# One more seven-product part in the last layer's down product, and slab sums and roundings moved

### What is the reference?

```python
def conv_ffn(x, w_up, conv_w, conv_b, w_down):          # first block, two layers
    u = causal_depthwise_conv(x @ w_up.astype(x.dtype), conv_w, conv_b)
    g, val = jnp.split(u, [FFN_DIM], axis=-1)
    return (jax.nn.gelu(g) * val) @ w_down.astype(x.dtype)
...
    hf = rms_norm_2(x, g_ffn)                            # second block, end of hybrid_layer
    x = x + jnp.square(jax.nn.relu(hf @ w_up)) @ w_down
    return x
```

### What does the change do?

The last layer gets a third seven-product part (chunks 16 to 23) and only chunks 24 to 31 stay plain, so each half of output chunk 7 is a sum over 8 chunks, not 16. The sums and the spread of the final norm's first half move from inside the second half's product to behind it. Slab sums beside the up products run one slab or two further ahead, and are left out at the chunks right before a part's products; inside the products they follow a table, `SUMS_AHEAD`. On ScalarE in the second block, the rounding of an even chunk, and of a part's last chunk, moves ahead of the wait for the next scaled chunk.

```diff
-MIXED = (((0, 8), (8, 16), (16, 24), (24, 32)), ((0, 8), (8, 16), (16, 32)))
+MIXED = (((0, 8), (8, 16), (16, 24), (24, 32)),) * 2
+SUMS_AHEAD = ({"a11": 3, "s2": 3, "s3": 3}, {"a11": 2, "s1": 2})
@@ tensor, last_product (its group and waits follow: part 3, chunk 24 + k)
-                specs = mat("w_down_2", 1, P * 7, 32)[16:32]
-                for k in range(16):
+                specs = mat("w_down_2", 1, P * 7, 32)[24:32]
+                for k in range(8):
@@ tensor, the end
             last_product(0, {})
-            last_product(1, {4: lambda: last_sums(0), 8: lambda: last_spread(0)})
+            last_product(1, {})
+            last_sums(0)
             wait_bank(1)
             stay_busy(4)
+            last_spread(0)
             last_sums(1)
@@ scalar, hybrid
+                        if part and c == c0 + 2:
+                            A.wait_ge(product, (("down2", L, part - 1, 1), "a22", 1))
+                        if behind is not None and (behind % 2 == 0 and behind < plain or c0 == c):
+                            split2(behind)
+                            behind = None
                         A.wait_ge(scaled, ("up2", L, c))
...
-                        if part and c == c0 + 2:
-                            A.wait_ge(product, (("down2", L, part - 1, 1), "a22", 1))
                         if behind is not None:
                             split2(behind)
                         behind = c
-                        if c == 31 or (c == c1 - 1 and c1 < 32):
+                        if c == 31:
                             split2(c)
-                            behind = None
@@ vector, group_sums
-                    sums_for((key, f))
+                    if f in SUMS_AHEAD[g]:
+                        sums_for((key, f), SUMS_AHEAD[g][f])
@@ vector, network
-                                sums_for(("up", L, c, 0), 3)
+                                if c not in (8, 16):
+                                    sums_for(("up", L, c, 0), 5)
...
-                        sums_for(("up", L, c, 1), 4)
+                        sums_for(("up", L, c, 1), 5)
@@ vector, hybrid
-                        if not (part and c == c0):
-                            sums_for(("up2", L, c), 4)
+                        if not (part and c == c0) and (c < c1 - 1 or c1 == 32):
+                            sums_for(("up2", L, c), 5)
```

More of the change, by code:

```diff
@@ L1116, in last_product @@
                 bank, cols = last_banks[half], slice(256 * half, 256 * half + 256)
-                group = ("down2", 1, 2, 7)
-                specs = mat("w_down_2", 1, P * 7, 32)[16:32]
-                for k in range(16):
+                group = ("down2", 1, 3, 7)
+                specs = mat("w_down_2", 1, P * 7, 32)[24:32]
+                for k in range(8):
                     if k in between:
@@ L1128, in last_product @@
                     T.wait_ge(w_low, slab)
-                    T.wait_ge(low, ("hid2", 1, 16 + k))
+                    T.wait_ge(low, ("hid2", 1, 24 + k))
                     if k == 0:
@@ L1134, in last_product @@
                     pe.matmul(o, wh, rl[:, cols], start=False, stop=False)
-                    last = pe.matmul(o, wl, rh[:, cols], start=False, stop=(k == 15))
+                    last = pe.matmul(o, wl, rh[:, cols], start=False, stop=(k == 7))
                 last.then_inc(*product.tick(group + (half,)))
@@ L1906, in last_residuals @@
                 for o in range(7):
-                    event = ("down2", 1, 2, o)
+                    event = ("down2", 1, 3, o)
                     V.wait_ge(product, event)
@@ L2575, in vector @@
                 cols = slice(256 * half, 256 * half + 256)
-                V.wait_ge(product, ("down2", 1, 2, 7, half))
+                V.wait_ge(product, ("down2", 1, 3, 7, half))
                 V.wait_ge(resid, last_sum[7])
```

### What did one profiled run look like?

One profiled execution on the slowest core, in us unless ns is written; L12 is line 12 of the kernel. 1 busy time (PEld: TensorE's weight loads), 2 busy tenths in 40 slices (PEclk: granted clock), 3 DMA queues, 4 the chain that ended last, 5 costly groups with the idle time before them and its releaser, 6 DMA issues.

```text
span 2778.6 us, 36086 instructions
## 1 busy us (share of the span) xinstructions
PE 2744.0 (99%) x14289; PEld 2301.3 (83%) x14289; DVE 1631.2 (59%) x2620; ACT 1310.5 (47%) x1913; POOL 1403.0 (50%) x599
## 2 busy tenths in 40 slices
PE   9999999999999999999999999999999999999999
PEld 8876888988888888887778888888877778888887
DVE  4676666655676685547666446763466674476312
ACT  4665434334864343334774343443345844444331
POOL 3222474744554656443455447666434564466642
PEclk9999999999999999999999999999999999999999
DMA  4222323232232323232222332233222223323331
GB/s 154 92 69 84 99 97 101 99 91 76 91 122 91 107 76 122 69 99 90 71 76 84 99 122 99 72 103 121 76 92 77 62 91 95 117 76 107 114 99 54
DMA packets 75896, 259.49 MB, mean 93 GB/s; under 512 B 9984, under 2 KB 12032, under 8 KB 75728
## 3 DMA queue, kind: packets, MB, share of 16 engines
q1 hardware_dynamic: 74432, 256.13, 28.6%
q10 hardware_dynamic: 1296, 1.05, 0.1%
HBM read 254.95 MB, written 2.13 MB: 93 GB/s over the span
## 4 chain that ended last, share of the span: by engine, by line
PE 90%; DVE 5%; ACT 2%; issue 1%; DMA 1%; POOL 1%; SPq 0%; DVEq 0%; ACTq 0%
PE ps L571 23%; PE ps L572 23%; PE ps L573 23%; PE ps L837 3%; PE ps L839 3%; PE ps L838 3%; PE ps L647 2%; DVE pt L1838 2%; PE ps L678 2%; PE ps L661 1%; PE ps L704 1%; PE ps L705 1%; PE ps L706 1%; ACT w_hi L1188 1%; POOL w_lo L2602 1%
## 5 line engine op out<-in xcount | busy, mean ns | idle before, releaser
L2602 POOL TENSOR_TENSOR w_lo<-raw,w_hi 128x1024 fp32r<-128x1024 f32 x325 | 797.0, 2454 | 932.4 <-ACT w_hi L1188 932.2
L571 PE MATMUL ps<-xs,w_hi 128*128 128x512 f32 x2176 | 859.6, 395 | 1.6 <-DVE xs L1784 1.6
L572 PE MATMUL ps<-xs,w_hi 128*128 128x512 f32 x2176 | 847.3, 389 | 0.0
L573 PE MATMUL ps<-xs,w_lo 128*128 128x512 f32 x2176 | 847.1, 389 | 0.0
L1188 ACT ACTIVATE w_hi<-raw 128x1024 fp32r<-128x1024 f32 x326 | 343.4, 1055 | 485.7 <-PE ps L573 395.3
L571 PEld LDWEIGHTS ps<-xs,w_hi 128*128 128x128 f32 x2176 | 408.5, 188 | 95.4 <-issue 7.8
L572 PEld LDWEIGHTS ps<-xs,w_hi 128*128 128x128 f32 x2176 | 408.6, 188 | 86.8 <-issue 3.8
L573 PEld LDWEIGHTS ps<-xs,w_lo 128*128 128x128 f32 x2176 | 408.4, 188 | 85.8
L2602 POOL TENSOR_TENSOR w_lo<-pbuf,w_hi 128x1024 fp32r<-128x1024 f32 x126 | 316.1, 2511 | 311.7 <-ACT w_hi L1188 311.7
L837 PE MATMUL ps<-hid,w_hi 128*128 128x256 f32 x1008 | 288.0, 286 | 16.6 <-POOL w_lo L2602 9.9
L571 PE MATMUL ps<-hid,w_hi 128*128 128x512 f32 x724 | 284.5, 393 | 1.7 <-DVE hid L1777 1.7
(11 more groups left out here) (273 smaller groups left out, 3922.3 us busy)
## 6 DMA issues: line engine op xcount, KB each, us to landing
raw<-in_weights SPq DMA_DIRECT2D x333, 512.0 KB, 3.5
pbuf<-in_weights SPq DMA_DIRECT2D x137, 512.0 KB, 3.6
btab<-in_rel SPq DMA_DIRECT2D x8, 256.0 KB, 3.8
hT<-in_x SPq DMA_DIRECT2D x3, 512.0 KB, 7.0
btab<-in_heads SPq DMA_DIRECT2D x6, 256.0 KB, 3.9
tmp<-in_heads SPq DMA_DIRECT2D x6, 256.0 KB, 3.9
out<-tmp SPq DMA_DIRECT2D x8, 128.0 KB, 1.9
out<-tmp ACTq DMA_DIRECT2D x8, 128.0 KB, 1.9
```

The source lines that it names most:

```text
L571: pe.matmul(banks[bank][:], wh, rh, start=(k == 0), stop=False)
L572: pe.matmul(banks[bank][:], wh, rl, start=False, stop=False)
L573: last = pe.matmul(banks[bank][:], wl, rh, start=False, stop=(k == len(specs) - 1))
L2602: gp.tensor_tensor(w_lo[:, n % NPAIR, :], whole(n), w_hi[:, n % NPAIR, :].bitcast(F32), ALU.subtract).then_inc(*w_low.tick(n))
```

### What were the times without the change?

| what | before |
|---|---|
| median of 3 runs | 2780.11 us |
| profiled execution: time, span | 2780.4 us, 2778.6 us |
| TensorE matmul busy | 2744.0 us (99%), 14289 matmuls |
| VectorE busy | 1631.2 us (59%) |
| ScalarE busy | 1310.5 us (47%) |
| GpSimd busy | 1403.0 us (50%) |
| TensorE's share of the chain that ended last | 90% |
| share of the slab sums (line 1838) in that chain | 2% |

### What did the forecast say?

The prediction took TensorE to bound the kernel nearly everywhere. It summed +2 us for the third part and -6 us for the moved work to -4 us, hence 2776 us, 8 times in 10 within 2769 to 2783 us.

### What happened to the run time?

Change in run time: +0.3%.

The changed kernel takes 2788.71 us (median of 7 runs, 2788.56 to 2789.39) against 2780.11 us (2779.36 to 2781.82) for the kernel before: a ratio of 1.003, 95% interval 1.0021 to 1.004. It is 8.6 us slower. The profiled execution took 2788.62 us, its span is 2786.8 us (before 2778.6).

A forecast was written before the change was run, and what follows sets the result against it.

The forecast's parts named there:

- a rounding of the weights ahead of the last chunk's split: TensorE's waits for GpSimd's low halves in the products, 9.9 us: with earlier sums, this should remove some 6 us.
- The way to the other side: Third product waits for the last odd chunk, about 1 us in ten parts, old waits stay: 2790 us; slower by over 0.2%: 0.13.
- The third part as a loss: Last layer: 41.5 us of seven-product matmuls replace 56 plain triples of 38.1 us; less 1.3 us at the end, costs 2 us.
- The end: Output chunk 7: stretch between the halves' residuals grows from 7.4 to about 9 us; of 2 x 2.9 us some 1.3 gained.
- The slab sums: Earlier sums, with weights rounded ahead of the last chunk's split, remove some 6 us of TensorE's 9.9 us waits for GpSimd.

### Why was the prediction wrong?

**Outcome.** 2776 us was forecast (2769 to 2783); the kernel before took 2780.1 us and the changed one 2788.7 us. **The main cause is one move on ScalarE: rounding a part's last odd chunk behind the next step's weights.** With that move alone undone, and all else as changed, the kernel took 2776.7 us, 12.0 us less; put alone into the kernel before, it made that 10.7 us slower (2791.2 us against 2780.5).

**The step that failed.** The prediction said that "a rounding of the weights ahead of the last chunk's split should remove" part of the 9.9 us for which TensorE waits for GpSimd's low halves: ScalarE was to round the next weight slab first and a part's last odd hidden chunk after it. Those waits fell, to 4.2 us. But the moved slab sums alone bring them to 5.6 us (with the odd chunk put back), so the new order had little left to take there; by itself, in the kernel before, it brought them to 6.1. What it did in both kernels was to hold back the other operand of the same products, a chain that the prediction had not followed to its end and had at nothing in its sum. VectorE needs ScalarE's high half of the odd chunk before it can make the low half, scale the next chunk and add the first product's residuals, and TensorE's third product needs those. In four of the six parts ScalarE stood 3.08 us for a weight slab's place ahead of the odd chunk; in each layer's first part GpSimd began a slab 3.6 us earlier, and a pair sum of VectorE took 2.18 us beside it and not 0.43. In the changed kernel TensorE waits 8.5 us in ten places for residuals, with the odd chunk put back 1.0 us in three (before it was 5.8 us in nine, all at the seventh product). Each of the second block's six parts is 1.7 to 2.1 us longer than with the odd chunk put back (46.34 against 44.62, 44.02 against 41.95, and so on), 11.7 us in all.

**The way to the other side was the one that came.** The prediction named it: the moved split makes the third product wait for the last odd chunk, 2790 us. It put it at 1 us in ten parts with the old waits staying; it was about 2 us in six parts, since the order changed in the second block only, and the old waits did not stay. So the mechanism was seen, and that 2790 lies so near 2788.7 is luck: the 10 us and the 2 us of the third part would by themselves have made 2792. It got a chance of 13%, for slower by over 0.2%.

**The third part as a loss: right in sign, sized a little low.** The last layer's third seven-product part was forecast at +2 us, as 41.5 us of products for 38.1 us of plain triples (three matmuls of 512 columns) less 1.3 us at the end. With the part alone the kernel took 3.5 us more (2784.0 against 2780.5): 41.5 us for 38.1 as forecast, 1.0 us in the part ahead of it, for which the sum had nothing, and 0.9 us back at the end. 336 matmuls of 256 columns and 168 of 512 are the same columns, and at 0.12 us a step the first take 40.3 us even without a wait. What the scheme saves here is output chunk 7's work, which lies at the end, where most of it is not gained.

**The end: right in kind, its gain sized a little high.** The last output chunk is made in two halves of 256 tokens, and the sums of the first half's final norm moved behind the second half's product. The stretch between the two halves' residuals was put at about 9 us for 7.4; it took 8.5 us. Of the 5.8 us that TensorE's chunk 7 lost, 0.8 us is gained, not 1.3, because the rest behind half 1's residual, which the sum left as it was, grew from 9.7 to 10.7 us: TensorE stood 3.8 us, and the last matmuls ran slower (three filler matmuls took 1.63 us where they took 0.94). The granted clock fell from 1.00 to 0.50 at 2775.1 us, while TensorE stood; before, it fell at 2773.1 us, when TensorE's last matmul was over.

**The slab sums: right, sized a little high.** Some 6 us were expected from the moves, the sums of weight slabs further ahead and the rounding together. With the odd chunk put back, the nine parts that both kernels have sum to 381.8 us (422.1 less the new part's 40.3) against 386.3 before: 4.5 us. It would be 7.4 us without one part: the second of the first block's second layer grew from 42.3 to 45.2 us in every kernel with the moved sums, with a wait of 2.5 us for VectorE's low half of the last odd chunk. From 1034.3 us on, at the end of that wait, the granted clock was 0.50 for 3.4 us, and a matmul's step there was 0.21 us and not 0.12, which is over 1 us more. Ahead of the wait two slab sums took 3.4 and 2.7 us beside GpSimd's work, where both took 1.2 us in the layer before; that this is the whole of that wait was not tried.

So without the one move the change is worth -3.7 us (2776.7 us, ratio 0.9986, 0.9976 to 0.9995), within a microsecond of the sum that was written. That is luck in part: the third part with its end comes to +1.5 us there, not +2, the other nine parts to -4.5 us, not -6, and the 6 us had counted the rounding that is undone in this kernel.

### What carries over to other kernels?

When a wait has two sides, here a weight and an operand of the same product, removing the side that ended last shows the other: follow both chains to the matmul before an order is changed. An in-order engine that is put to wait for a slot (ScalarE, 3.1 us for a weight slab's place) holds back everything behind it in its program, so work that another engine waits for goes ahead of such a wait. And when several moves come in one change, undo them one at a time: here one of them cost 12 us and hid a gain of 3.7.

### What did the runs show of the hardware that was not expected?

A VectorE operation on two operands in SBUF was held up while GpSimd worked on SBUF. VectorE and GpSimd in the changed kernel, first part of the second block:

```profile
1682.67 2.49 POOL L2609 TENSOR_TENSOR w_lo<-pbuf,w_hi 128x1024 fp32r<-128x1024 f32 x1 [0.32 <-ACT w_hi L1191]
...
1682.82 0.41 DVE L1855 SCALAR_TENSOR_TENSOR tmp<-tmp,ps 128x256 f32<-128x256 f32 x1
1683.27 2.18 DVE L1858 SCALAR_TENSOR_TENSOR tmp<-tmp 128x256 f32<-128x256 f32 x1
1685.37 0.41 DVE L1860 SCALAR_TENSOR_TENSOR tmp<-tmp,ps 128x256 f32<-128x256 f32 x1
```

The first of the three pair sums has one operand in PSUM (`ps`) and takes 0.41 us beside GpSimd's slab; the second has both in SBUF (`tmp`), takes 2.18 us and ends at 1685.45, 0.29 us after GpSimd (1685.16). With the last odd chunk put back, GpSimd starts that slab only at 1686.30 and the same pair sum takes 0.43 us:

```profile
1683.16 0.43 DVE L1859 SCALAR_TENSOR_TENSOR tmp<-tmp 128x256 f32<-128x256 f32 x1
...
1686.30 2.39 POOL L2610 TENSOR_TENSOR w_lo<-pbuf,w_hi 128x1024 fp32r<-128x1024 f32 x1 [4.06 <-ACT w_hi L1191]
```

This is how the earlier weight slowed VectorE in that part: not by more work, but by when GpSimd starts.

The Trainium skill, "SBUF — State Buffer", section "Who interferes with whom", says that the pair of ports that the two engines share is an exclusive lock, that a VectorE instruction with two SBUF inputs contends with a GpSimd instruction that reads SBUF, that issue order decides who blocks, and that with at most one SBUF input (outside VectorE's two-port modes) there is no contention. The rows of the changed kernel agree with it: GpSimd's slab began first, and beside it the two-input form took 2.18 us and the form with one operand in PSUM 0.41 us.
